# A streaming encoder trunk: norm phases that feed three projections chunk by chunk, and phases linked by counters instead of barriers

### What is the reference?

```python
def trunk_layer(x, c, pos, hist, ...):
    mod = silu(c) @ ada_w + ada_b
    shift, scale, gate = split(mod, 3)
    h = rmsnorm(x, norm_w) * (1.0 + scale) + shift
    proj = h @ w_in                        # split among the branches
    (rq, rk, rv, rz, fq, fk, fv, ff, fz, gq, gk, gv, ga, gb, gz, mg) = split(proj)
    o_ret  = retention(rotary(rq), rotary(rk), rv) ... * silu(rz)
    logf   = log_sigmoid(ff + fox_f_bias)  # cumulated over the rows
    o_fox  = forgetting_attention(fq, fk, fv, cumsum(logf)) * silu(fz)
    g, beta = -exp(a_log) * softplus(ga + dt_bias), sigmoid(gb)
    o_gdn  = gated_delta_rule(conv(gq), conv(gk), conv(gv), g, beta) ... * silu(gz)
    out = sum(branches @ w_branch * sigmoid(mg)) @ w_out
    return x + gate * out
```

### What was edited?

The phases share one block. Each has one of two sets of semaphores in turn, and GpSimd clears the set of the phase before once all engines have left that. An engine that enters a phase waits until the others have left the one before (`done`), all but TensorE, which waits only for single counters; the branch outputs' stores have a counter of their own (`o_stored`). In the norm phase the gates have split weights of their own (`wx`), and gates, query and, in layer 1, two segments of the key are accumulated chunk by chunk in eight banks. In layer 1 one VectorE operation multiplies x with weight and root; the low part is one operation as well. In layer 0 the modulations run by two ahead of the chunks. The gate chain has parts of it moved to ScalarE, and its memsets to GpSimd. The retention groups' first block is split a phase earlier, fox copies V before its maxima, and in delta the projections have three banks and the sums of the output norm borrow others.

```diff
+        def enter(eng, me, nr, outs=0):
+            if nr >= 2:
+                eng.wait_ge(sets_cleared, nr - 1)
+            if nr >= 1 and me != "pe":
+                for who in done:
+                    if who != me:
+                        eng.wait_ge(done[who], nr)
+                if outs:
+                    eng.wait_ge(o_stored, outs)
+            if nr >= 1 and me == "pool":
+                eng.sem_clear(clears[(nr - 1) % 2])
+                eng.sem_inc(sets_cleared, 1)
+        def leave(eng, me):
+            if me == "pe":
+                eng.sem_inc(done[me], 1)
+            else:
+                eng.drain().then_inc(done[me], 1)
...
+                BANKS = [(0, 1, 2), (3, 4, 5), (6, 7, 0)]
+                early = [(GATE, s) for s in range(3)] + [(QUERY, s) for s in range(3)]
+                if not first_layer:
+                    early += [(KEY, 0), (KEY, 1)]
+                late = [(KEY, s) for s in range(3) if (KEY, s) not in early]
...
+                    def products(k):
+                        if first_layer:
+                            pe.wait_ge(*((level_x, k // 2 + 1) if k % 2 else (h_ready, k // 2 + 1)))
+                        else:
+                            pe.wait_ge(h_ready, k + 1)
+                        for what, s in early:
+                            if k == 0 and s == 0:
+                                await_split(pe, L, what)
+                            product(what, s, k)
+                    if first_layer:
+                        pe.wait_ge(fixed_set, 5)
+                        mods(0)
+                        turn_mods(0)
+                        mods(1)
+                        turn_mods(1)
                     pe.wait_ge(roots, 3)
-                    for s, (a, w) in enumerate(SEGS):
                         for k in range(KC):
+                        products(k)
+                        if first_layer and k < 2:
+                            mods(2 + k)
+                        if first_layer and k in (0, 2):
+                            turn_mods(2 + k // 2)
...
+                        normalise(0)
+                        for k in range(KC):
+                            if k + 1 < KC:
+                                normalise(k + 1)
+                            dve.wait_ge(h_hi, k + 1)
+                            for c, (a, w) in enumerate(KINDS):
+                                ins = dve.scalar_tensor_tensor(hs[:, 1, k, a:a + w], x[:, k, a:a + w],
+                                                               modT[:, L, k, c:c + 1],
+                                                               hs[:, 0, k, a:a + w].bitcast(F32),
+                                                               ALU.add, ALU.subtract)
+                            ins.then_inc(h_ready, 1)
...
-                B0, NB, SUM_BANK = 5, 2, 7
+                B0, NB, SUM_BANKS = 5, 3, (3, 3, 0)
-            front_turns = [24, 4, 10, 2, 4]
+                front_turns = [24, 12, 12, 2, 4]
...
-            barrier()
+                    leave(dve, "dve")
```

More of the change, by code:

```diff
@@ L218, in build @@
[L218 to L250, removed]
@@ L272, in await_split @@
[L272 to L290, removed]
@@ L313, in split_blocks @@
[L313 to L361, removed]
-            for r in range(2):
-                for j in range(4):
-                    mm = pe.matmul(ps[32 * j:32 * j + 32, bank, 0:P * n], cT[:, 2 * j + r, :], w_[:, :, 2 * j + r, :],
-                                   start=(r == 0), stop=(r == 1))
-            return mm
@@ L369, in turn_rows @@
-        def turn_rows(pe, bank, at, rows, n):
-            for i in range(n):
-                mm = pe.matmul(ps[:, bank, at + 2 * i:at + 2 * i + 2], rows[:, P * i:P * i + P], pick,
-                               start=True, stop=True)
-            return mm
-        def add_bias(dve, L, n, count, src):
-            return dve.tensor_tensor(modT[:, L, n:n + count, :], src.rearrange("p (n c) -> p n c", c=2),
-                                     adab[:, L, n:n + count].unsqueeze(2).to_broadcast([P, count, 2]), ALU.add)
@@ new lines, in build, with o_count @@
+        done = {e: ctx.enter_context(nc.semaphore(f"done_{e}")) for e in ("sp", "pool", "pe", "act", "dve")}
+        sets_cleared = ctx.enter_context(nc.semaphore("sets_cleared"))
+        o_stored = ctx.enter_context(nc.semaphore("o_stored"))
+        clears = []
+        def o_count(L, groups):
+            return 32 * (10 * L + groups)
+        def enter(eng, me, nr, outs=0):
[10 more added lines that the diff above has]
+                eng.sem_inc(sets_cleared, 1)
@@ L505, in _ @@
+                    await_split(pe, L, 2)
+                    for what, s in late:
+                        if s == 2:
+                            pe.wait_ge(gates_raw, 1)
+                        for k in range(KC):
+                            product(what, s, k)
+                    pe.wait_ge(evacuated, 6)
+                    pe.wait_ge(gates_raw, 3)
+                    leave(pe, "pe")
                 @block.scalar
                 def _(act):
+                    enter(act, "act", nr)
@@ new lines, in _ @@
+                            if k % 2:
+                                ins.then_inc(conv_done, 1)
+                                continue
+                            link(ins)
+                            for c, (a, w) in enumerate(((0, SEQ), (SEQ, DEC))):
+                                ins = dve.tensor_scalar(hs[:, 1, k, a:a + w], x[:, k, a:a + w],
+                                                        modT[:, L, k, c:c + 1], None, ALU.add)
+                            ins.then_inc(h_ready, 1)
@@ L722, in swap_halves @@
                                   start=True, stop=True).then_inc(bank_ready, 1)
-                    for n in range(5):
-                        swap_halves(n)
+                    for m in range(5):
+                        if m == 3 and g:
+                            pe.wait_ge(done["act"], nr)
+                        swap_halves(m)
                     await_split(pe, L, first + 1)
@@ L811, in _ @@
                     turns(fill, 120)
+                    pe.wait_ge(act_took, 12)
+                    pe.wait_ge(evacuated, 17)
+                    leave(pe, "pe")
                 @block.scalar
                 def _(act):
+                    enter(act, "act", nr)
                     for e, (t, c) in enumerate(VN):
@@ L880, in _ @@
                         taken(m)
+                    leave(act, "act")
                 @block.vector
                 def _(dve):
+                    enter(dve, "dve", nr)
                     st = [0]
@@ new lines, in _, with fox_group, blocks_of, last_p @@
+                    leave(dve, "dve")
+            def fox_group(block, L, g, ph, nr):
+                work = ph.enter_context(nc.sbuf_tensor(f"sb_fox{L * 4 + g}", [P, 16344 + 2 * TOK], F32))
+                qT = work[:, 0:TOK]
+                at = TOK
+                kT = work[:, at:at + FKEYS]
+                at += FKEYS
+                V = work[:, at:at + 13 * P].rearrange("p (t c) -> p t c", c=P)
+                at += 13 * P
+                fk = work[:, at:at + 2 * FKEYS].rearrange("p (h c) -> p h c", h=2)
+                at += 2 * FKEYS
+                fd = work[:, at:at + 2 * 9 * P].rearrange("p (h t c) -> p h t c", h=2, t=9)
+                at += 18 * P
+                lg = work[:, at:at + 2048].rearrange("p (b c) -> p b c", b=2)
+                at += 2048
+                PT = work[:, at:at + 2048].rearrange("p (b c) -> p b c", b=2)
+                at += 2048
+                mx = work[:, at:at + 18 * 5].rearrange("p (s c) -> p s c", c=5)
+                at += 90
+                zs, oo = work[:, at:at + TOK], work[:, at + TOK:at + 2 * TOK]
+                at += 2 * TOK
+                gbuf = [work[:, at:at + TOK], work[:, at + TOK:at + 2 * TOK]]
+                vT = oo
+                gi = L * 4 + g
+                first = FOX_FIRST + FOX_N * g
+                VN = [(0, 4), (4, 4), (8, 1)]
+                todo = []
+                if L == 0:
+                    todo += [(0, 16 + 2 * g), (0, 17 + 2 * g)]
+                if L + 1 < DEPTH:
+                    todo += [(L + 1, 6 * g + i) for i in range(6)]
+                rounds = len(todo) // 2
+                round_at = {2 * r + 1: r for r in range(rounds)}
+                ada = mrow = None
+                if todo:
+                    ada = ph.enter_context(nc.sbuf_tensor(f"sb_ada_fox{L * 4 + g}", [P, 2, KC, P], F32))
+                    mrow = ph.enter_context(nc.sbuf_tensor(f"sb_mod_rows{L * 4 + g}", [P, len(todo) * P], F32))
+                B0, NB = 6, 2
+                def blocks_of(t):
+                    if t < 8:
+                        return [(P * b, P, b) for b in range(t + 1)]
+                    return [(SEQ + P * b, P, 8 + b) for b in range(4)] + [(SCAN_OFF, DEC, 12)]
+                entry = {}
+                order = 3
+                for t in range(9):
```

(162 more changed lines are left out.)

773 lines of the change are left out of this document (384 added, 389 removed).

### What does the profiler show before the change?

One profiled execution on the slowest core, in us unless ns is written; L12 is line 12 of the kernel. 1 busy time (PEld: TensorE's weight loads), 2 busy tenths in 40 slices (PEclk: granted clock), 3 DMA queues, 4 the chain that ended last, 5 costly groups with the idle time before them and its releaser, 6 DMA issues. The chain is left out here.

```text
span 3162.3 us, 55678 instructions
## 1 busy us (share of the span) xinstructions
PE 2948.4 (93%) x24012; PEld 2686.5 (85%) x24012; DVE 1106.3 (35%) x2568; ACT 1014.3 (32%) x1822; POOL 801.0 (25%) x520
## 2 busy tenths in 40 slices
PE   5999999999999999999959999999999999999996
PEld 3988888888898898999948888888888898899995
DVE  3312233233433433155143212343334433422632
ACT  4121423323434544222041214233325534531201
POOL 0221212212313323332212122212213313333320
PEclk7999999999999999999969999999999999999998
DMA  5111223223212211253222112212212211123323
GB/s 217 61 55 49 105 93 116 105 87 115 74 54 56 60 47 56 92 178 101 92 104 68 69 36 90 88 44 90 84 43 57 66 47 56 60 86 142 129 98 142
DMA packets 109956, 269.39 MB, mean 85 GB/s; under 512 B 38992, under 2 KB 45264, under 8 KB 108688
## 3 DMA queue, kind: packets, MB, share of 16 engines
q1 hardware_dynamic: 109712, 265.83, 24.8%
HBM read 208.20 MB, written 57.60 MB: 84 GB/s over the span
## 5 line engine op out<-in xcount | busy, mean ns | idle before, releaser
L254 PE MATMUL ps<-sb_h_split,sb_w_split 128*128 128x364 f32 (+1 forms) x3312 | 1180.7, 356 | 76.8 <-PEq L227 29.6
L256 PE MATMUL ps<-sb_h_split,sb_w_split 128*128 128x364 f32 (+1 forms) x3312 | 1092.7, 330 | 0.1
L255 PE MATMUL ps<-sb_h_split,sb_w_split 128*128 128x364 f32 (+1 forms) x3312 | 1092.6, 330 | 0.0
L254 PEld LDWEIGHTS ps<-sb_h_split,sb_w_split 128*128 128x128 f32 x3312 | 629.8, 190 | 145.4 <-issue 90.0
L308 POOL CAST sb_w_split<-sb_w_raw 128x1024 fp32r<-128x1024 f32 x154 | 166.4, 1081 | 1957.5 <-PE ps L256 1614.0
L255 PEld LDWEIGHTS ps<-sb_h_split,sb_w_split 128*128 128x128 f32 x3312 | 630.3, 190 | 6.4
L256 PEld LDWEIGHTS ps<-sb_h_split,sb_w_split 128*128 128x128 f32 x3312 | 627.4, 189 | 0.4 <-issue 0.4
L310 POOL TENSOR_TENSOR sb_w_split<-sb_w_raw,sb_w_split 128x1024 fp32r<-128x1024 f32 x154 | 370.5, 2406 | 12.3
L1230 DVE COPY sb_fox<-ps 128x512 f32<-128x512 f32 (+3 forms) x208 | 109.0, 541 | 290.4 <-PE ps L1112 289.9
L296 ACT ACTIVATE sb_raw_qk<-ps 128x364 f32<-128x364 f32 (+2 forms) x176 | 64.5, 393 | 347.0 <-PE ps L256 347.0
L1171 ACT ACTIVATE sb_fox<-sb_fox 128x128 f32<-128x128 f32 (+5 forms) x144 | 111.2, 773 | 98.2 <-DVE sb_fox L1208 98.0
(11 more groups left out here) (263 smaller groups left out, 4332.0 us busy)
## 6 DMA issues: line engine op xcount, KB each, us to landing
sb_w_raw<-in_wblk SPq DMA_DIRECT2D x154, 512.0 KB, 5.5
sb_ada_fox<-in_adaw SPq DMA_DIRECT2D x32, 512.0 KB, 4.3
sb_raw_qk<-scratch_gate SPq DMA_DIRECT2D x24, 544.0 KB, 3.7
sb_fox<-scratch_fcum SPq DMA_DIRECT2D x8, 1600.0 KB, 7.2
sb_w_raw<-in_wbr SPq DMA_DIRECT2D x48, 256.0 KB, 4.2
scratch_gate<-sb_fox SPq DMA_DIRECT2D x16, 544.0 KB
scratch_gate<-sb_delta SPq DMA_DIRECT2D x16, 544.0 KB
sb_h_split<-scratch_o SPq DMA_DIRECT2D x16, 544.0 KB, 10.5
```

Of the source, the lines that this page charges most:

```text
L254: pe.matmul(out, w_hi, x_hi, start=first, stop=False)
L255: pe.matmul(out, w_hi, x_lo, start=False, stop=False)
L256: return pe.matmul(out, w_lo, x_hi, start=False, stop=last)
```

### How fast was the old version?

| | |
|---|---|
| time, median of 3 runs | 3165.72 us (3160.05 to 3172.92) |
| profiled execution, its own time | 3164.03 us |
| span of the profile | 3162.3 us |
| TensorE matmul busy | 2948.4 us, 93% |
| TensorE weight load busy (overlaps) | 2686.5 us, 85% |
| VectorE busy | 1106.3 us, 35% |
| ScalarE busy | 1014.3 us, 32% |
| GpSimd busy | 801.0 us, 25% |
| mean granted clock of TensorE | 0.978 of full speed |

### What was expected?

TensorE, busy for 93% of the span, was taken to bound the kernel. Seams and groups 50, layer 1 17 and layer 0 10 us sum to 77 us, from 3165.7 to about 3088 us, range 3060 to 3122.

### Faster or slower?

Faster: a run takes 2.8% less time than it did.

The changed kernel takes 3077.78 us (median of 4 runs, 3075.36 to 3083.43), the kernel before 3169.32 us over its runs on the same chip: 91.5 us less, a ratio of 0.9718 with a 95% interval of 0.969 to 0.9745. The matmuls are the same 24012; what went is TensorE's idle time and some of its slow time.

What follows compares the result with a forecast made beforehand.

Steps and rivals of the forecast that it cites:

- TensorE bounds the kernel: Whole kernel: TensorE busy for 93% of the span, matmuls unchanged, so only its idle time and slower pace can be won.
- Seams and groups, put at 50 us: Seams between the 25 phases, and delta and retention groups: 63 us of TensorE waits go, counted as 50 us.
- the wait read as the squares': Delta groups: TensorE waits 14.1 us for ScalarE's squares; a third bank and more projection between sums were to remove it.
- The 36.6 us at the barriers: Phase seams: barriers cost 29.6 + 7.0 us in 22 waits, to be won by linking phases.
- the split's wait: Retention groups: TensorE waits 12.6 us for GpSimd's split of their first block, to go by splitting a phase earlier.
- Layer 0, put at 10 us: Layer 0's norm phase: modulations run ahead (14.5 us of waits) and chunks feed gates and query, winning about 10 us.
- Layer 1, put at 17 us: Layer 1's norm phase: 31 us earlier start, less about 4 us and 10 us, gives some 17 us.
- 31 us of earlier start: Layer 1's norm phase: TensorE's unbroken run of projections can begin near 1613 instead of 1643.94.
- 4 us of products done before: Layer 1's norm phase: the few products already done before 1643.94, about 4 us, taken off the win.
- 10 us for a new wait of retention behind the gate chain: After layer 1's norm phase: the gates' chain finishes after the key, retention's ScalarE starts late, costing 10 us.
- The strongest way to end slower: Seams 2 us dearer than barriers and stalled retention: 22 seams, two chains cost 70 us, about 3185 us; slower, chance 0.03.

### Why was the prediction right in its sum, and where a term was mis-sized?

**The main cause.** The 91.5 us come from two halves of one size. Linked phases and changed groups, with the order of the products and VectorE's sequence put back in the norm phases, won 45.1 us (3124.44 us); these two on top won 46.7 us (3077.78 us). The order of the products by chunks, in both layers, is the larger piece: with segments in order again the kernel took 32.5 us longer, 14.4 us in each norm stage. With VectorE's old sequence, which differs in layer 1 alone, it took 14.0 us longer, 10.0 us in that norm stage, and both losses add up. The other half hangs on TensorE running ahead: made to wait for all engines at each phase, the kernel lost 56.2 us, 36.2 of them around the two norm phases. That is more than the 45.1 us, as the halves are not independent: the changed norm phases end with the gate chain (the exponential, logarithm, scans and stores behind the gates' projection) still open, and a TensorE that has to wait for it stands still for 10.6 and 17.6 us, where the barriers of the kernel before took 1.6 and 2.1 us. The earlier split of the retention groups' first block, fox's earlier copy of V and layer 0's modulations ahead were not undone by themselves.

**Forecast 3088 us, measured 3077.78 us**, inside 3060 to 3122. The win was put at 77 us from 3165.7 and is 91.5 us beside the kernel before on the same chip, 86.3 us by the two spans. The statement that TensorE bounds the kernel and only its idle time and slow pace can be won held: 67.0 us of idle time and 19.3 us of busy time at the same matmuls.

**Seams and groups, put at 50 us: held in sum** (45.1 us alone; 46.6 us by the stages behind the norm phases, or 51.4 us without the 4.8 us that are charged to layer 1 below). The pieces were of other sizes, so that the sum held is in part luck: for the delta groups, eight barriers and the wait read as the squares' made about 27 us and the groups won 13.2 us, while the fox groups, where about 13 us of barriers were counted, won 20.8 us. The 36.6 us at the barriers are gone, and the split's wait fell from 12.6 to 4.2 us. The delta groups' 14.1 us were read as a wait for ScalarE's squares; the releaser that the waits of before name is the logarithm, which has to free a bank. The wait for the squares lay hidden behind the barrier and the lateness of TensorE. With linked phases and the delta groups put back it came out, 24.5 us beside 14.0 us, and the clock fell to half behind it (in the first group 0.53 from 818 to 825 us against 1.00), so that the kernel took 33.4 us longer. So the change to the delta groups was no win of its own to be added to that of the seams: it kept the linking from costing more in these groups than it gave. What the eight groups won in the end is 13.2 us, about their eight barriers, with part of it given back at the sums of the output norm, a new wait of 7.4 us.

**Layer 0, put at 10 us: held**, 10.6 us in its norm stage.

**Layer 1, put at 17 us: mis-sized.** The step was 31 us of earlier start, less 4 us of products done before, less 10 us for a new wait of retention behind the gate chain. The start was right: root to unbroken run fell from 35.4 to 4.5 us, and the stage from 93.5 to 64.2 us, 29.3 us. The new wait was not 10 us but 4.7 us, and it came not where ScalarE enters but later, at the turning of the key. ScalarE is late, as the step had it: its first operation of the retention phase starts at 1628.05, 16.9 us behind TensorE's first at 1611.12. But TensorE had more work of its own at hand than the step gave it: it was busy for 28.88 of the 28.90 us from 1611.1 to 1640, with swaps and value tiles for three banks. So layer 1 won 29.3 us in its norm stage, and gave back in its first retention group what layer 0's group won there (5.0 us; layer 1's 0.2 us): 24.5 us net, where 17 were forecast. That the wait is the chain's was shown by projecting the key last: the group then took 115.9 us instead of 120.6.

**The strongest way to end slower** (entries and drains dearer than a barrier, and norm chains that stall retention, about 3185 us) did not come. Even with TensorE waiting for every engine at every phase, the time was 3134.02 us: a linked seam then cost a fox group 1.2 us and a delta group 0.9 us more than running ahead, below the 1.7 us that a barrier had shown.

### What carries over to other kernels?

A wait that a barrier hides is not gone: when TensorE is let run ahead, list what it will reach next and how early, and give it work of that length there, or what the linking won is lost again at the next engine. When a phase makes its input in pieces, feed every product that wants a piece at once, one accumulating bank for each, as well as making the production itself shorter; in layer 1's norm stage the order was worth 14.4 us and the shorter production 10.0 us. Put work that others wait for in a long chain ahead of work that only fills: the gates ahead of the key took away a wait of 4.7 us, and the norm stage grew no longer, though the whole time moved by no more than its spread (1.9 us).

### What did the hardware show that I had not expected?

A wait can cost more than its length, as the clock can fall behind it. With the earlier order of the delta groups in linked phases, the stages of the eight groups held as much idle time of TensorE as in the kernel before, 57.3 against 57.8 us, but in longer pieces: 3.0 us and more at the squares and up to 2.2 us behind that, where before no such wait was over 1.8 us. The granted clock over each layer's four groups was 0.97 and 0.96 in the mean instead of 1.00, and the groups took 17.3 us longer, all of it pace. In the first group TensorE stood still for 3.03 us, ran the sums of two segments, and stood still for 1.31 us again (columns: stretch, its length, then busy us and instructions of TensorE's matmuls, its weight loads, VectorE, ScalarE, GpSimd; then TensorE's granted clock, the DMA share and GB/s):

```profile
814.30:817.30 3.00, 0.01 (x1) 0.01 (x1) 0.65 (x1) 2.28 (x3) 0.57 (x1) 1.00 0.00 0
...
817.70:821.00 3.30, 1.99 (x4) 0.63 (x2) 1.85 (x3) 3.27 (x5) 0.00 (x0) 0.50 0.05 1
821.00:824.50 3.50, 3.49 (x10) 2.96 (x11) 2.59 (x4) 3.48 (x6) 0.00 (x0) 0.50 0.87 110
```

The clock was at half (1.2 instead of 2.4 GHz) from 817.7 us, when the second wait had not come, so the second is not what brought it down. Single waits did it too. Of the four waits of 3.1 us in the retention groups of the kernel before, two were followed by half clock and two were not; here one of each:

```profile
144.80:148.00 3.20, 3.19 (x11) 3.19 (x12) 0.00 (x0) 0.00 (x0) 3.12 (x2) 0.53 0.51 160
265.60:269.00 3.40, 3.38 (x22) 3.35 (x23) 0.64 (x1) 0.00 (x0) 3.32 (x2) 1.00 0.54 154
```

With TensorE waiting for all engines at each phase, a single wait of 3.8 us was followed by 6.1 us at half clock:

```profile
233.50:239.60 6.10, 6.08 (x9) 2.94 (x10) 0.50 (x3) 0.00 (x0) 0.00 (x0) 0.50 0.87 293
```

In the kernel before, waits of at most 1.8 us in the delta groups and 1.7 us at the barriers left the clock at 1.00 over the same stages (832 to 1307 us, by busy time and clock of that stretch). Whether a second wait close behind the first makes the slow stretch longer is not shown. The Trainium skill, "TensorE: Matmul & The Clock Gate", section "HAM oscillation — how this bites in real kernels", describes a kernel that falls back to the slow clock at every tile because each short burst of matmuls ends in a wait, and pays for the return every time. The trace agrees in kind: with the earlier order every one of the eight groups had its slow stretch.
